# Four reorderings in a two-block network: sums of squares, first panels, first FFN, expert step and tail

## The chip, the cores and the metric

One core of a Trainium2 chip runs the whole program in one launch. The metric is device time in microseconds (us) of that launch. Three runs of the kernel before took 1523.67, 1529.24 and 1532.47 us; the median is 1529.24.

## The reference, cut to what matters

Everything is fp32, with 256 tokens of width 1024. The first block has two layers. The even layer is a norm, `h @ w_in + b`, a gated spatial mix and a gated convolution of 31 taps, and an output projection that is added to `x`. The odd layer is a norm, QKV, dilated attention and an output projection. After each comes an FFN. The second block has three mixers, one projection, and a mixture of experts.

```
def rms_norm(x, g):
    return x * rsqrt(mean(x * x, axis=-1) + EPS) * g
def conv_ffn(x, norm_g, w_up, conv_w, conv_b, w_down):
    u = causal_dwconv(rms_norm(x, norm_g) @ w_up, conv_w, conv_b)   # 3 taps
    gate, val = split(u, 2)
    return x + (silu(gate) * val) @ w_down                          # 2816 wide
def expert(xi, e):              # 32 experts, top 2 of one group for each token
    return (silu(xi @ w_gate[e]) * (xi @ w_up[e])) @ w_down[e]      # 512 wide
# logits of the router: rms_norm(x) * (1 + scale) + shift, times 1024 x 36
# result: x + gate_f * (sum over the chosen experts of weight * expert(h))
```

## The kernel before, in words

Activations lie transposed: 8 tiles (KD) of 128 channels x 256 tokens. Weights come as a stream of panels, each giving one output tile of 128 channels (512 KB), through a ring of four slots that SyncE (SP) loads. All engines work from programs written out by hand and are tied by semaphores; nothing is planned at run time.

**Panels.** The first 16 (the even `w_in`) are multiplied as plain fp32 (`linear`, `product`, L711). From panel 16 on each weight is split in two halves: ScalarE (ACT) writes `w_hi` (L1472, in the FFN loops L1478), then VectorE (DVE, L1908) or, for every fourth panel, GpSimd (POOL, L1875) writes `w_lo`, and TensorE (PE) does three products for each of the 8 tiles (L692 to L694). DVE's and POOL's `w_lo` read two tensors in SBUF.

**Opening.** PE waits for `x` and the columns, sums the squares (`stream_sum`, L731: ones times `sq`), ACT takes Ln and Exp, DVE writes `h = x * gain * rs` (L1939), and then four pairs of panels follow, each with one modulation step (`modulation`, L907, with a 1 MB `ada` load). DVE's convolution (124 taps) runs from the first gate tile (`gate_tile`) on.

**Projections.** `project` does eight panels; after each from the third on it sums the squares of an `x` tile two back, 128x256 against ones. DVE adds each result to `x` (`residual`), ACT squares it. In the third projection `route(m)` stands in that place: the router's logits of a tile (L772) and its squares against one column of ones (L774).

**First FFN.** One pass of the loop is 4 panels. ACT applies tap 0 from PSUM (`tap0`, L1543), DVE taps 1 and 2 (L1981, L1990); for j = 1 and 3 ACT does Silu (L1560) once DVE has freed the bank of the panel before, DVE multiplies (L1997) and splits the product (`hid_hi` L1967, `hid_lo` L1971). After each j ACT writes the `w_hi` of the panel four ahead. In the first FFN the panel of j = 3 is the one whose `w_lo` POOL writes; in the second it is another.

**Expert step** (`moe_step`, 32 times, 6 MB of weights each, three sets of buffers that SP fills as `half_used`, C and E come). PE's order is: gate and up, k = 0 to 7 (L1404, L1408, in groups of 4), signal C; `moe_combine` of the expert before (L1374); four transposes (L1420, L1422), signal D; `moe_gather` for an expert four ahead (L1364); down (L1431), signal E. Between these, ACT does Silu (L1853) and DVE the product (L2599) after C and before the transposes; DVE copies the transposed rows (L2601) after D and before down; ACT and DVE split the result after E (L1858, L2606), which the next combine needs.

**Tail.** PE reads a flag and branches, combines the last expert, signals `y`; DVE adds 8 tiles to `x` (L2617); SP stores them in two halves.

Of the kernel before, what the change touches and what calls it, by code (L numbers as in the profile page):

```python
# [29 lines left out]
P = 128  # L30
# [152 lines left out]
def program(nc, A, out):  # L183
# [3 lines left out]
    with ctx:  # L187
# [275 lines left out]
        xc0 = a.take(KH * T).rearrange("p (k t) -> p k t", k=KH)  # L463
        vt0 = a.take(NT * HALF).rearrange("p (c f) -> p c f", c=NT)
# [28 lines left out]

        TURNS = ((0, 0), (1, 0), (0, 1), (1, 1))
# [11 lines left out]
        def _(sp):  # L506
# [153 lines left out]
            sp.wait_ge(stored, 32)  # L660


        @block.tensor
        def _(pe):
# [100 lines left out]
            def route(m):  # L765
# [4 lines left out]
                for c in range(NT):  # L770
                    tokens = slice(c * P, (c + 1) * P)
                    pe.matmul(mixbank(0)[:, c * 36:(c + 1) * 36], x[:, m, tokens], wsmall[:, m, 16:52],  # L772
                              start=m == 0 and c == 0, stop=m == KD - 1, skip_group_check=True)
                    mm = pe.matmul(mixbank(0)[:, 72 + c:73 + c], sq[:, m, tokens], K["ones"][:, 0:1], start=False,  # L774
                                   stop=m == KD - 1, skip_group_check=True)
                if m == KD - 1:
                    mm.then_inc(ev("logits_ready"), 1)

# [15 lines left out]
            def project(rows, first=False):  # L794

                if first:
# [3 lines left out]
                for m in range(2, KD):  # L800
# [120 lines left out]
            seen(act_tile, 2)  # L921
            pe.wait_ge(consts_loaded, 48)
            for m in range(KD):
                stream_sum([m])
            for pair in range(4):
                linear(h, 2, first=pair == 0)
                if pair == 0:
# [440 lines left out]
            def moe_combine():  # L1368
# [7 lines left out]
                return mm  # L1376
# [10 lines left out]
            def moe_step(it, s):  # L1387
# [8 lines left out]
                for k in range(KD):  # L1396
# [1296 lines left out]
```

## Time and profile before

| | |
|---|---|
| profiled execution, own time | 1524.76 us |
| its span, first to last instruction | 1522.6 us |
| median of three runs | 1529.24 us |
| PE busy | 1445.0 us, 95% |
| DVE, ACT, POOL busy | 50%, 38%, 19% |
| mean granted clock of TensorE | 0.992 |

A busy PE says only that matmuls were in its pipeline. In the page's forty slices (38 us each) the DMA engines are at 0.9 or more in the last twelve, at 421 to 427 GB/s until the last one: these are the expert steps. The first slices show DMA busy too, since the first panels, constants and modulation weights arrive together. Between them DMA is at half and PE at 0.9.

### The profile page before, as it was taken

To read this page: it belongs to the slowest core of one execution; us is meant where nothing else is said; L and a number is where in the kernel's file an instruction comes from. 1 tells how busy PE (TensorE), PEld (TensorE's weight loads), DVE (VectorE), ACT (ScalarE), POOL (GpSimd) and SP (SyncE) were. 2 spreads that over 40 slices of the span, in tenths; PEclk is the share of its full clock that TensorE was granted. 3 is DMA by queue.
4 is the path that set the end of the run, shared out by engine and by line. 5 is a ranking of instruction groups with operands and counts; after the bars stand their busy time and mean duration, and the time that the engine had idled before them with its cause. 6 is when DMAs were issued, how large, how long until landed. Compare 5 with 4: busy or idle time off the path is not lost.

```text
span 1522.6 us, 28468 instructions
## 1 busy us (share of the span) xinstructions
PE 1445.0 (95%) x11258; PEld 1208.2 (79%) x11258; DVE 765.3 (50%) x1406; ACT 572.7 (38%) x930; POOL 286.1 (19%) x118
## 2 busy tenths in 40 slices
PE   7988999999989999999999999998999999989896
PEld 5867999999948999998999888998566566555554
DVE  4954888648574888635463546644122222212122
ACT  3255555445354555437663126344111111111111
POOL 0001222212201122225863003772000000000000
PEclk9999999999999999999999999999999999999998
DMA  8684545664443555643543213668999999999995
GB/s 315 238 306 164 166 165 166 196 246 153 153 180 97 186 185 175 212 154 111 181 139 98 84 42 111 207 208 338 427 425 422 427 423 425 427 426 425 424 426 219
DMA packets 72097, 375.82 MB, mean 247 GB/s; under 512 B 8128, under 2 KB 8384, under 8 KB 49984
## 3 DMA queue, kind: packets, MB, share of 16 engines
q1 hardware_dynamic: 72000, 374.43, 65.3%
q8 instruction: 73, 1.20, 0.3%
q14 instruction: 24, 0.20, 0.0%
HBM read 373.35 MB, written 1.05 MB: 246 GB/s over the span
## 4 chain that ended last, share of the span: by engine, by line
PE 61%; issue 19%; SPq 7%; DMA 6%; DVE 5%; ACT 1%; POOL 1%; POOLq 0%; DVEq 0%; ACTq 0%
PE lin L692 9%; PE lin L693 8%; PE lin L694 8%; PE stat L1431 4%; PE mixp L1404 4%; PE mixp L1408 4%; DMA moe_low<-in_experts 4%; SPq L609 4%; PE lin L711 2%; PE stat L1364 2%; PE lin L1374 1%; DMA moe_high<-in_experts 1%; PE stat L692 1%; PE mixp L692 1%; PE mixp L693 1%
## 5 line engine op out<-in xcount | busy, mean ns | idle before, releaser
L692 PE MATMUL lin<-r_hi,w_hi 128*128 128x256 f32 x1464 | 425.4, 291 | 10.5 <-POOL w_lo L1875 5.1
L693 PE MATMUL lin<-r_lo,w_hi 128*128 128x256 f32 x1464 | 415.5, 284 | 0.0
L694 PE MATMUL lin<-r_hi,w_lo 128*128 128x256 f32 x1464 | 415.4, 284 | 0.0
L692 PEld LDWEIGHTS lin<-r_hi,w_hi 128*128 128x128 f32 x1464 | 282.0, 193 | 20.3 <-POOL w_lo L1875 6.7
L693 PEld LDWEIGHTS lin<-r_lo,w_hi 128*128 128x128 f32 x1464 | 282.3, 193 | 0.8
L694 PEld LDWEIGHTS lin<-r_hi,w_lo 128*128 128x128 f32 x1464 | 282.1, 193 | 0.0
L1875 POOL TENSOR_TENSOR w_lo<-ring,w_hi 128x1024 fp32r<-128x1024 f32 x43 | 110.7, 2575 | 560.4 <-ACT w_hi L1478 297.3
L1879 POOL TENSOR_TENSOR w_lo<-ring,w_hi 128x1024 fp32r<-128x1024 f32 x71 | 175.1, 2484 | 191.0 <-ACT w_hi L1472 190.9
L1908 DVE TENSOR_TENSOR w_lo<-ring,w_hi 128x1024 fp32r<-128x1024 f32 x129 | 161.6, 1257 | 85.8 <-ACT w_hi L1478 65.5
L1478 ACT ACTIVATE w_hi<-ring 128x1024 fp32r<-128x1024 f32 x124 | 129.7, 1049 | 57.3 <-PE mixp L694 49.1
L1472 ACT ACTIVATE w_hi<-ring 128x1024 fp32r<-128x1024 f32 x119 | 124.1, 1050 | 34.2 <-PE lin L694 16.7
L2599 DVE TENSOR_TENSOR moe_low<-moe_low,mixp 128x256 f32<-128x256 f32 x32 | 13.5, 422 | 207.7 <-ACT moe_low L1853 207.7
L1853 ACT ACTIVATE moe_low<-mixp 128x256 f32<-128x256 f32 x32 | 12.3, 385 | 221.9 <-PE mixp L1408 221.9
L711 PE MATMUL lin<-h,ring 128*128 128x256 f32 x400 | 89.5, 380 | 3.0 <-DVE h L1939 3.0
L711 PEld LDWEIGHTS lin<-h,ring 128*128 128x128 f32 x400 | 75.0, 190 | 16.4 <-issue 6.7
L2606 DVE SCALAR_TENSOR_TENSOR e_y_lo<-stat,moe_high,e_y_hi 128x512 fp32r<-128x512 f32 x32 | 24.0, 751 | 117.3 <-ACT e_y_hi L1858 117.3
L1431 PE MATMUL stat<-moe_high,moe_low 128*64 128x512 f32 x352 | 80.4, 598 | 0.0
L1560 ACT ACTIVATE sgf<-ub 128x256 f32<-128x256 f32 x44 | 18.4, 418 | 119.1 <-DVE ub L1990 119.1
L1404 PE MATMUL mixp<-moe_low,h 128*64 128x256 f32 x352 | 53.4, 382 | 6.6 <-DMA moe_low<-in_experts 4.0
L1404 PE MATMUL mixp<-moe_low,cat 128*64 128x256 f32 x352 | 53.4, 382 | 5.2 <-DMA moe_low<-in_experts 2.8
L1431 PEld LDWEIGHTS stat<-moe_high,moe_low 128*64 128x64 f32 x352 | 23.2, 136 | 40.7 <-issue 37.8
L1858 ACT ACTIVATE e_y_hi<-stat,moe_high 128x512 fp32r<-128x512 f32 x32 | 22.0, 687 | 88.1 <-PE stat L1431 88.1
(477 smaller groups left out, 2719.6 us busy)
## 6 DMA issues: line engine op xcount, KB each, us to landing
ring<-in_panels SPq DMA_DIRECT2D x272, 512.0 KB, 4.0
moe_low<-in_experts SPq DMA_DIRECT2D x64, 1024.0 KB, 22.8
moe_high<-in_experts SPq DMA_DIRECT2D x22, 2048.0 KB, 24.8
aring<-in_ada SPq DMA_DIRECT2D x24, 1024.0 KB, 6.0
ring<-in_experts SPq DMA_DIRECT2D x20, 1024.0 KB, 26.9
moe_high<-in_experts SPq DMA_DIRECT2D x20, 1024.0 KB, 22.0
cst<-in_experts SPq DMA_DIRECT2D x10, 1280.0 KB, 24.0
sq<-in_experts SPq DMA_DIRECT2D x10, 1024.0 KB, 29.5
```

Of the source, the lines that this page charges most:

```text
L609: sp.dma_start(dst[s][:, 4 * half:4 * half + 4, :].rearrange("p k f -> p (k f)"), A["experts"][e, part, :, half * 2048:(half + 1) * 2048]. ...
L692: pe.matmul(o, w_hi[:, slot, c], r[0], start=start, stop=False, skip_group_check=True)
L693: pe.matmul(o, w_hi[:, slot, c], r[1], start=False, stop=False, skip_group_check=True)
L694: return pe.matmul(o, w_lo[:, slot, c], r[0], start=False, stop=stop, skip_group_check=True)
L711: mm = pe.matmul(lin[b][:, 0:T], w[:, i, :], rhs[:, i, :], start=i == 0, stop=i == k - 1)
L1404: pe.matmul(o[:, 0:T], lhs, gate_weights(slot, k)[:, half * T:(half + 1) * T], start=k == 0, stop=k == KD - 1, skip_group_check=True)
L1431: mm = pe.matmul(statbank(1)[64 * half:64 * half + 64, :], e_hidT[:, k % 2, k // 2, :], down_weights(slot, k, half), start=k == 0, stop=k ...
L1472: act.activation(w_hi[:, n % RING, :], ring[:, n % RING, :], ACT.Copy).then_inc(w_hi_ready, 1)
L1478: act.activation(w_hi[:, n % RING, :], ring[:, n % RING, :], ACT.Copy).then_inc(w_hi_ready, 1)
L1875: pool.tensor_tensor(w_lo[:, POOL_SLOT, :], ring[:, POOL_SLOT, :], w_hi[:, POOL_SLOT, :].bitcast(F32), ALU.subtract).then_inc(w_split_pool, 1)
L1879: pool.tensor_tensor(w_lo[:, n % RING, :], ring[:, n % RING, :], w_hi[:, n % RING, :].bitcast(F32), ALU.subtract).then_inc(w_split_pool, 1)
L1908: dve.tensor_tensor(w_lo[:, n % RING, :], ring[:, n % RING, :], w_hi[:, n % RING, :].bitcast(F32), ALU.subtract)\
```

## The change

- *Sums of squares.* In each of three projections DVE adds the squares of tiles 1 to 5 into tile 0 (`residual`), and PE sums three tiles (0, 6, 7) after the last panel. `route` keeps its logits for each tile, one panel apart, and sums squares for three tiles.
- *First panels.* The first pair uses `h_raw = x * gain`, and its two outputs are multiplied by `rs` afterwards (`first_gate_tile`). Four matmuls on zeros (`warm`) precede the sums. Each modulation step stands one pair later.
- *First FFN.* For j = 3 ACT writes `w_hi` ahead of Silu.
- *Expert step.* Combine and gather stand between k = 3 and k = 4.
- *Tail.* `y` is signalled after each half of the combine, DVE takes the tiles in the order 0, 1, 4, 5, 2, 3, 6, 7, and SP stores four pairs.

```diff
+        h_raw = cat
+        warm = cv0[:, 0:2, :].rearrange("p k t -> p (k t)")
+        OUT_ORDER = (0, 1, 4, 5, 2, 3, 6, 7)
@@ SP, tail
-            for half in range(2):
-                sp.wait_ge(ev("x_out"), 4 * half + 4)
-                sp.dma_start(out[:, 4 * half:4 * half + 4, :], x[:, 4 * half:4 * half + 4, :]).then_inc(stored, 16)
+            for n in range(0, KD, 2):
+                m = OUT_ORDER[n]
+                sp.wait_ge(ev("x_out"), n + 2)
+                sp.dma_start(out[:, m:m + 2, :], x[:, m:m + 2, :]).then_inc(stored, 16)
@@ PE, route(m)
+                if m >= KD - 2:
+                    pe.wait_ge(ev("squares_summed"), 3 * SQUARE_SUMS)
+                    for k in ((0, m) if m == KD - 2 else (m,)):
+                        for c in range(NT):
                            mm = pe.matmul(mixbank(0)[:, 72 + c:73 + c], sq[:, k, c * P:(c + 1) * P], K["ones"][:, 0:1],
                                           start=False, stop=m == KD - 1, skip_group_check=True)
+            def summed_squares(n):
+                pe.wait_ge(ln_done, seen.now(ln_done))
+                pe.wait_ge(ev("squares_summed"), n * SQUARE_SUMS)
+                seen(sq_ready, KD - 2)
+                for k in (0, KD - 2, KD - 1):
+                    if k:
+                        pe.wait_ge(sq_ready, seen(sq_ready))
+                    mm = pe.matmul(stat[:, 0, :], K["ones"], sq[:, k, :], start=k == 0, stop=k == KD - 1, skip_group_check=True)
+                mm.then_inc(sums_ready, 1)
                seen(ln_done)
@@ PE, project
-                    if m >= 2 and first:
-                        route(m - 2)
-                    elif m >= 2:
-                        stream_sum([m - 2])
-                for m in (KD - 2, KD - 1):
-                    if first:
-                        route(m)
-                    else:
-                        stream_sum([m])
+                        for tile in (() if m == 2 else range(3) if m == 3 else (m - 1,)):
+                            route(tile)
+                if first:
+                    route(KD - 1)
+                else:
+                    summed_squares(len(squares_from))
@@ PE, opening
+            pe.wait_ge(act_tile, 1)
+            for _ in range(4):
+                pe.matmul(lin[3][:, :], warm[:, 0:P], warm, start=True, stop=True, skip_group_check=True)
             for pair in range(4):
-                linear(h, 2, first=pair == 0)
-                modulation(statbank(1), pair, 1)
+                linear(h_raw if pair == 0 else h, 2, first=pair < 2)
+                if pair:
+                    modulation(statbank(1), pair - 1, 1)
             linear(h, 4)
+            modulation(statbank(1), 3, 1)
@@ PE, moe_step
                     if k == 3:
                         mm.then_inc(half_used, 1)
+                        if not first:
+                            pe.wait_ge(M["yb"], it * 8 + s)
+                            pe.wait_ge(M["placed"], it * 16 + 2 * s)
+                            moe_combine()
+                        pe.wait_ge(M["sel"], it * 2 + (quad + 2))
+                        pe.wait_ge(M["hgT"], it * 8 + (s + 4))
+                        moe_gather(quad + 1, s % QUAD, statbank(0))
                 mm.then_inc(M["C"], 1)
-                if not isinstance(it, int) or it * 8 + s > 0:
-                    pe.wait_ge(M["yb"], it * 8 + s)
-                    pe.wait_ge(M["placed"], it * 16 + 2 * s)
-                    moe_combine()
                 pe.wait_ge(M["hid"], it * 8 + (s + 2))
                 pe.wait_ge(M["selw"], it * 8 + (s + 1))
...
                 mm.then_inc(M["D"], 1)
-                pe.wait_ge(M["sel"], it * 2 + (quad + 2))
-                pe.wait_ge(M["hgT"], it * 8 + (s + 4))
-                moe_gather(quad + 1, s % QUAD, statbank(0))
                 pe.wait_ge(M[f"d_loaded{slot}"], loads * (48 if slot == 2 else 16))
                 pe.wait_ge(M["dT"], it * 8 + (s + 2))
@@ ACT, opening, j == 0
+                    act.wait_ge(bank_free[0], 1)
+                    act.activation(sg0[:, j, :], sg0[:, j, :], ACT.Sigmoid, bias=col("b_in", 12)).then_inc(act_step, 1)
@@ ACT, ffn
+                        early = j == 3 and (panels.n + j) % RING == POOL_SLOT
+                        if early:
+                            split_hi_loop(panels.n + j + RING, it)
                         if j % 2 == 1:
                             panels.taken(j - 1, it)
                            act.activation(sgf[:, j // 2, :], ub[:, j - 1, :], ACT.Silu).then_inc(silu_done, 1)
-                        split_hi_loop(panels.n + j + RING, it)
+                        if not early:
+                            split_hi_loop(panels.n + j + RING, it)
@@ PE, moe_combine(done=None), after each j of four
+                    if done is not None and j % 2 == 1:
+                        mm.then_inc(done, 1)
@@ DVE, tail
-            dve.wait_ge(M["y"], 1)
-            for m in range(KD):
+            for n, m in enumerate(OUT_ORDER):
+                if n % 4 == 0:
+                    dve.wait_ge(M["y"], n // 4 + 1)
@@ DVE, residual(count, nth, gate)
+                    if 2 <= m < KD - 1:
+                        dve.wait_ge(sq_ready, squares_from[nth] + m)
+                        if m >= 3:
+                            dve.wait_ge(ev("squares_summed"), nth * SQUARE_SUMS + m - 2)
+                        dve.tensor_tensor(sq[:, 0, :], sq[:, 0, :], sq[:, m - 1, :], ALU.add).then_inc(ev("squares_summed"), 1)
@@ DVE, opening
+            for k in range(KD):
+                dve.tensor_scalar(h_raw[:, k, :], x[:, k, :], col("even_norm", k), None, ALU.mult).then_inc(h_ready, 1)
+            def first_gate_tile():
+                for j, dst in ((0, sg0[:, 0, :]), (1, hc0[:, 0, PADC:])):
+                    b = panels.done(j)
+                    dve.tensor_tensor(dst, lin[b][:, 0:T], rs[:, 0, :], ALU.mult).then_inc(bank_free[b], 1)
+                panels.advance(2)
+                dve.wait_ge(bank_free[b], panels.free[b])
+                dve.wait_ge(act_step, 1)
+                link(dve.scalar_tensor_tensor(hc0[:, 0, PADC:], hc0[:, 0, PADC:], col("b_in", 8), sg0[:, 0, :], ALU.add, ALU.mult))
```

## Rows read from the trace of the kernel before

**Rows 1.** Windows, experts: length, busy PE, PEld, DVE, ACT, POOL; PEclk, DMA share, GB/s.
```profile
1350.00:1400.00 50.00, 45.09 (x368) 26.35 (x366) 8.98 (x23) 6.12 (x13) 0.00 (x0) 1.00 1.01 425
```
**Rows 2.** Chain of waits, combines of steps 20 and 32: start, us, what.
```profile
1325.10 1.14 PE lin L1374 x16
...
1504.15 1.15 PE lin L1374 x16
```
**Rows 3.** Timeline of PE, first expert step: start, us, engine, line, what [idle before].
```profile
1065.39 0.65 PE L1404 MATMUL mixp<-moe_low,cat 128*64 128x256 f32 x4
...
1071.92 0.60 PE L1408 MATMUL mixp<-moe_high,cat 128*64 128x256 f32 x4
1073.46 0.44 PE L1420 MATMUL mixp<-cst,moe_low 128*128 128x128 f32 x2 [0.94 <-DVE moe_low L2599]
```
**Rows 4.** Timeline of DVE, first expert step.
```profile
1072.99 0.42 DVE L2599 TENSOR_TENSOR moe_low<-moe_low,mixp 128x256 f32<-128x256 f32 x1 [7.58 <-ACT moe_low L1853]
1074.16 0.42 DVE L2601 COPY moe_low<-mixp 128x256 f32<-128x256 f32 x1 [0.75 <-PE mixp L1422]
```
**Rows 5.** Timeline of PE, an expert step that waits for nothing.
```profile
1164.55 0.39 PE L1374 MATMUL lin<-e_place,e_y_hi 64*128 64x256 f32 x2
...
1165.70 0.44 PE L1420 MATMUL mixp<-cst,moe_low 128*128 128x128 f32 x2
...
1166.11 0.36 PE L1364 MATMUL stat<-e_sel,h_tm_hi 128*128 128x256 f32 x1
...
1167.24 3.65 PE L1431 MATMUL stat<-moe_high,moe_low 128*64 128x512 f32 x16
1170.72 0.60 PE L1404 MATMUL mixp<-ring,cat 128*64 128x256 f32 x4
```
**Rows 6.** Timeline of DVE, the lower half of the expert's result.
```profile
1171.66 0.75 DVE L2606 SCALAR_TENSOR_TENSOR e_y_lo<-stat,moe_high,e_y_hi 128x512 fp32r<-128x512 f32 x1 [3.67 <-ACT e_y_hi L1858]
```
**Rows 7.** Timelines of PE and DVE, the tail.
```profile
1514.24 0.58 PE L1374 MATMUL lin<-e_place,e_y_hi 64*128 64x256 f32 x2 [3.82 <-issue]
...
1516.36 3.23 DVE L2617 SCALAR_TENSOR_TENSOR x<-lin,mod,x 128x256 f32<-128x256 f32 x8 [4.42 <-PE lin L1374]
```
**Rows 8.** Timeline, the opening.
```profile
7.41 5.29 PE L731 MATMUL stat<-sq,cst 128*128 128x256 f32 x16 [7.41 <-ACT sq L1491]
...
15.71 7.14 PE L711 MATMUL lin<-h,ring 128*128 128x256 f32 x32 [3.02 <-DVE h L1939]
```
**Rows 9.** Timeline of PE, third projection, two neighbours in `route`.
```profile
1046.49 0.36 PE L774 MATMUL mixp<-cst,sq 128*128 128x1 f32 x2
1046.71 0.39 PE L772 MATMUL mixp<-wsmall,x 128*128 128x36 f32 x2
```
**Rows 10.** Windows, ten passes of the first FFN's loop; columns as in rows 1.
```profile
154.10:279.90 125.80, 120.72 (x982) 118.35 (x981) 108.71 (x171) 64.53 (x101) 26.61 (x11) 1.00 0.51 167
```
**Rows 11.** Timeline of POOL, one `w_lo` in the first FFN and one in the second.
```profile
217.02 2.66 POOL L1875 TENSOR_TENSOR w_lo<-ring,w_hi 128x1024 fp32r<-128x1024 f32 x1 [9.91 <-ACT w_hi L1478]
...
569.82 2.42 POOL L1875 TENSOR_TENSOR w_lo<-ring,w_hi 128x1024 fp32r<-128x1024 f32 x1 [9.14 <-ACT w_hi L1478]
```
**Rows 12.** Timeline of ACT, first FFN: tap 0 of j = 3, and `w_hi` for POOL.
```profile
212.61 0.55 ACT L1543 ACTIVATE ub<-lin,colp 128x256 f32<-128x256 f32 x1
...
215.89 1.04 ACT L1478 ACTIVATE w_hi<-ring 128x1024 fp32r<-128x1024 f32 x1
```
**Rows 13.** Timeline of DVE, first FFN; last row: in QKV.
```profile
213.73 0.28 DVE L1967 CAST hid_hi<-sgf 128x256 f32 x1
213.93 1.22 DVE L1908 TENSOR_TENSOR w_lo<-ring,w_hi 128x1024 fp32r<-128x1024 f32 x1
...
215.46 0.41 DVE L1971 TENSOR_TENSOR hid_lo<-sgf,hid_hi 128x256 f32 x1
...
217.58 2.25 DVE L1967 CAST hid_hi<-sgf 128x256 f32 x1 [0.16 <-DVE sgf L1997]
...
351.35 2.62 DVE L2141 TENSOR_TENSOR mixers<-mixers 128x256 f32<-128x256 f32 x1
```

More of the change, by code:

```diff
@@ L794, in project @@
             def project(rows, first=False):
+                squares_from.append(seen.now(sq_ready))
                 if first:
@@ L925, in _ @@
             for pair in range(4):
-                linear(h, 2, first=pair == 0)
-                if pair == 0:
+                linear(h_raw if pair == 0 else h, 2, first=pair < 2)
+                if pair == 1:
                     pe.wait_ge(silu_done, seen(silu_done))
-                modulation(statbank(1), pair, 1)
+                if pair:
+                    modulation(statbank(1), pair - 1, 1)
             linear(h, 4)
+            modulation(statbank(1), 3, 1)
             v_taken = list(panels.free)
@@ L1366, in moe_gather, with moe_combine @@
                 mm.then_inc(M["A"], 1)
-            def moe_combine():
+            def moe_combine(done=None):
                 for j in range(4):
@@ L1437, in moe_last @@
                 pe.wait_ge(M["placed"], 2 * e + 2)
-                moe_combine().then_inc(M["y"], 1)
+                moe_combine(M["y"])
             for e in range(E):
@@ L1575, in _ @@
             for j in range(4):
-                take(sg0[:, j, :], ACT.Sigmoid, bias=col("b_in", 12 + j))
-                panels.advance(1)
+                if j == 0:
+                    act.wait_ge(bank_free[0], 1)
+                    act.activation(sg0[:, j, :], sg0[:, j, :], ACT.Sigmoid, bias=col("b_in", 12)).then_inc(act_step, 1)
+                    seen(act_step)
+                    panels.advance(2)
+                else:
+                    take(sg0[:, j, :], ACT.Sigmoid, bias=col("b_in", 12 + j))
+                    panels.advance(1)
             for j in range(4):
@@ L1939, in scale_stream, with residual @@
                     dve.scalar_tensor_tensor(h[:, k, :], x[:, k, :], gain(k), rs[:, 0, :], ALU.mult, ALU.mult).then_inc(event, 1)
-            def residual(count, gate=None):
+            def residual(count, nth, gate=None):
                 for m in range(count):
@@ L2043, in modulations @@
                 dve.tensor_tensor(out, bank[:, 0:16].rearrange("p (i j) -> p i j", i=4), bias, ALU.add).then_inc(mod_read, 1)
-            for half in range(2):
-                dve.memset(hc0[:, 2 * half:2 * half + 2, 0:PADC], 0.0).then_inc(act_tile, 1)
+            dve.memset(warm, 0.0).then_inc(act_tile, 1)
+            dve.memset(hc0[:, :, 0:PADC], 0.0).then_inc(act_tile, 1)
             dve.wait_ge(act_tile, 2)
             dve.wait_ge(consts_loaded, 48)
+            for k in range(KD):
+                dve.tensor_scalar(h_raw[:, k, :], x[:, k, :], col("even_norm", k), None, ALU.mult).then_inc(h_ready, 1)
             scale_stream(lambda k: col("even_norm", k), h_ready)
             taps, last = [0] * KH, [0] * KH
+            def first_gate_tile():
+                for j, dst in ((0, sg0[:, 0, :]), (1, hc0[:, 0, PADC:])):
+                    b = panels.done(j)
+                    dve.tensor_tensor(dst, lin[b][:, 0:T], rs[:, 0, :], ALU.mult).then_inc(bank_free[b], 1)
+                panels.advance(2)
+                dve.wait_ge(bank_free[b], panels.free[b])
+                dve.wait_ge(act_step, 1)
+                link(dve.scalar_tensor_tensor(hc0[:, 0, PADC:], hc0[:, 0, PADC:], col("b_in", 8), sg0[:, 0, :], ALU.add, ALU.mult))
             def gate_tile(j):
@@ L2078, in centre @@
                 dve.wait_ge(centred, n)
-            gate_tile(0)
+            first_gate_tile()
             convolve((0,), 16)
@@ L2130, in _ @@
                 lower_tiles(KH + half + 1, slice(2 * half, 2 * half + 2), 2)
-            residual(8)
+            residual(8, 0)
             ffn(0)
@@ L2189, in _ @@
             split_lo(OUT1 + 4)
-            residual(8)
+            residual(8, 1)
             ffn(1)
```

15 lines of the change are left out of this document (8 added, 7 removed).

## The prediction

> **What bounds the kernel now.** I read the windows first. In the expert steps the DMA engines are at 1.01 and 425 GB/s, PE is busy 45 of 50 us, and the granted clock is 1.00 although PE pauses in each step [rows 1]. So the last part looks bound by transfers. The chain of waits says more. Steps 20 and 32 combine 179.05 us apart, 14.92 us per step [rows 2], with waits for expert weights between them. But an earlier step waits for nothing and is shorter. From its combine to the next step's first matmul are 1170.72 - 1164.55 = 6.17 us [rows 5], and gate and up are 15 groups in 1071.92 - 1065.39 = 6.53 us, 0.435 each, 16 in 6.96 [rows 3], with 0.05 at the change: 13.18 us. PE is thus faster than the transfers by 1.74 us in each step; it enters with three experts loaded, lives on them for some 17 steps, and only then waits. The end is the transfers' end plus one tail, and the reader is to see that there are two ceilings close together: 14.92 for DMA, 13.18 for PE with everything hidden.
>
> Ahead of the experts PE sets the pace in opening and projections: the neighbours of `route` follow each other at 0.22 us [rows 9]. In the first FFN POOL's `w_lo` comes each 9.91 + 2.66 = 12.57 us, in the second each 9.14 + 2.42 = 11.56 [rows 11]; in ten passes of the first PE is idle 5.1 us and DVE 17 [rows 10].
>
> All sums are made against the profiled execution, 1524.76 us, which is its span of 1522.6 and 2.16 around it. The median of the runs shown, 1529.24, lies 4.5 above it.
>
> **Expert step.** Combine and gather are moved, not removed, and no load or other DMA is added. What counts is what they hid. In the order before, the combine covers Silu and product, and the gather covers DVE's copy. The first step, which has no combine, shows the bare first wait: the last group starts at 1071.92, hands over at 1072.35 (0.43 later), and the transposes start at 1073.46, so 1.11 us [rows 3], ended by DVE's product at 1072.99 + 0.42 = 1073.41 [rows 4]. The second: the copy starts 0.70 after the transposes and takes 0.42 [rows 4]; with the same 0.05 to PE that the product shows, down starts 1.17 after the transposes. Before, transposes and gather fill 1167.24 - 1165.70 = 1.54 [rows 5].
>
> The new step: gate and up 7.01, combine 1165.70 - 1164.55 = 1.15, gather 1167.24 - 1166.11 = 1.13, wait 1.11, transposes and copy 1.17, down 1170.72 - 1167.24 = 3.48 [rows 3 to 5]: 15.05 us, 1.87 more than 13.18. In the middle of gate and up the combine needs DVE's lower half of the last result; that is done at 1171.66 + 0.75 = 1172.41 [rows 6], 1.69 after the step's start at 1170.72 [rows 5], while k = 3 ends 3.5 after it, so nothing waits there. Behind PE's two new waits stand the transposes and down, and behind these the next step; ACT and DVE have nothing else on the path. C comes 2.3 us later, so SP issues the second halves 2.3 later, and E's loads too. They have over two steps (30 us) before use, so this is covered. The price of a step lies between 0 (both waits covered by something I don't see) and 1.87 + 0.3 (PE changes its tile shape twice more, and the 0.05 of such a change may be more elsewhere). I take 1.87: each part is a row of the same instructions.
>
> The result is that PE needs 15.05 us where transfers need 14.92. PE no longer catches up with them, the three loaded experts buy nothing, and the steps are bound by PE from the first to the last: 13.9 for the first (no combine) and 31 x 15.05 = 466.55, together 480.45. Before, from 1065.39 [rows 3] to the end of the last down, 1504.15 + 1.15 + 1.54 + 3.48 = 1510.3 [rows 2, 5], it was 444.9. Growth: 35.5 us.
>
> **Opening.** The sums run at 5.29/16 = 0.33 us an instruction, the first pair at 7.14/32 = 0.223 [rows 8]. TensorE's granted clock is 1.00 over both, so the record doesn't show why; the first matmuls after rest are slow, and `warm` puts these ahead of 7.41. Then the sums end at 7.41 + 16 x 0.223 = 10.98 and the raw pair starts there instead of at 15.71, 4.7 earlier. DVE's eight scalings run while ACT squares. `rs` is then needed for the second pair, 7.1 later, and has 4 us for Ln, Exp and the first `h`. DVE has two more multiplications (0.4 each) ahead of the convolution. I take -4.6; bounds -3.0 (only the norm's gap goes, 15.71 - 12.70) and 0 (convolution or loads hold what follows), nearest to the first. The modulation steps are moved, same count; their loads come at the same times and are wanted a pair later, which hides them.
>
> **Sums of squares.** One sum is two instructions, 2 x 0.223 = 0.45. Of eight, five stood between panels and the last three after the last panel, beside the wait for the last tile's square; three stay there. Five times 0.45 is -2.2 in each of two projections, -4.4. DVE's five adds (0.42, as its product in rows 4) lie beside PE's panel of 11.56/4 = 2.9 us [rows 11], in which DVE has one `w_lo` of 1.22 [rows 13] and one add, 1.6 us; if DVE were late instead, the gain would go, so 0 to -2.7 each. In the third, four column matmuls per tile at 0.11 each [rows 9] are 0.44, for five tiles 2.2; part of it stood after the last panel, where the last tile's square is waited for. I take -1.9 to the start of the experts, bounds -1.0 and -2.2, and -1.3 for the expert loads, which start at the last panel.
>
> **First FFN.** The rows promise 12.57 - 11.56 = 1.01 us on ten passes. ACT would write `w_hi` for POOL right after tap 0, at 213.16 and not at 215.89 [rows 12], 2.7 us earlier, and PE's idle time [rows 10] would go. I don't believe in the gain. DVE is busy 10.9 of 12.6 us of a pass [rows 10], and what it still waits for is ACT's Silu and `w_hi` of j = 1, which wait for DVE in turn; its cast takes 2.25 instead of 0.28 because POOL's subtraction runs over it, from 217.02 to 219.68 [rows 11, 13]. POOL now starts 0.09 after `w_hi` ends; with the early one it asks at 213.16 + 1.04 + 0.09 = 214.29. DVE's own `w_lo` holds from 213.93 to 215.15, so POOL ends near 217.5, and what stands over it is `hid_lo` at 215.46 [rows 13]. In QKV such an operation, two inputs from SBUF, took 2.62 while POOL had its `w_lo` (the last row of its group) [rows 13]. So `hid_lo` ends near 217.75 instead of 215.87: a stall of 1.9 us replaces one of 1.97. The time of a pass stays, and PE then waits for DVE's `w_lo` instead. I take -0.6; bounds -11 (ten passes and the end) and +5 (POOL comes first and holds DVE's `w_lo`, half a us more in each pass).
> The Trainium skill, SBUF — State Buffer, "SBUF: two separate sides", says the pair of ports that the two engines share is locked exclusively, for a DVE operation with two SBUF inputs as well, and that the one that comes first keeps it for its whole instruction. By that rule `hid_lo` is blocked and the edit gives nothing; if only casts were blocked, it would give about 10 us. The 2.62 us row agrees with the rule.
>
> **Tail.** The combine takes 1516.36 - 1514.24 = 2.12 us; DVE may start after half, -1.05 [rows 7]. DVE's eight adds (3.23) stay. The last store follows the last add, 1516.36 + 3.23 = 1519.6, with half the bytes, and ends 3.0 later; with a quarter I take -0.55, between 0 and -1.2. The two more DMA issues on SP lie beside the adds. Together -1.6. Below it: 1522.6 - 1510.3 = 12.3 becomes 10.7.
>
> **Sum.** The experts start at 1065.39 - 4.6 - 4.4 - 0.6 - 1.9 = 1053.9. With 480.45 the last down ends at 1534.3, with 10.7 the span is 1545.0, and with 2.16 the time is 1547.2: 22.4 above the profiled execution, 1.2% above the median.
>
> **Rivals.**
> *Transfers stay the bound (faster).* If the new waits cost under 0.8 us a step, PE stays below 14 and DMA sets the end: everything moves by 4.6 + 4.4 + 0.6 + 1.3 = 10.9 and the tail by 1.6, so about 1512. For it: DMA is at 1.01 throughout, and in the later steps PE has pauses at the half-loads that the moved work could fill. Against: the bare wait of 1.11 alone, in the first step, is already more. It turns at a step of 14.3 us, where time equals the old. 8%.
> *The waits are partly covered.* Step between 14.3 and 14.8: 1524 to 1539. Nothing in the rows covers them. 11%.
> *The first FFN does gain.* 10 us less, 1537 to 1538. For it: rows 10 and 11. Against: rows 13. 13%.
> *What is ahead gives nothing (the change does part of what it says).* Loads or DVE hold the opening and the projections: +9, 1556. The POOL order of the first FFN: +5, 1552. Together 8%.
> *Forecast*, 1542 to 1552: 60%.
>
> The time is that of the forecast, 1547. The range of 1535 to 1555 takes in the gain of the first FFN and part of the covered waits, and of the other side most. Under 0.5% of 1529 (7.6 us, about what a measurement of this kernel can tell from no change; three runs spread over 9): faster is the first rival, 8%; same, within 1521.6 to 1536.9, is half of the second, 6%; slower 86%.
>
> **What would show it.** In the profile after: the pitch of L1374 near 15.05 us in every step and no wait for expert DMA on PE; waits of PE for L2599 near 0.9 and for L2601 near 0.8, 31 or 32 times each; DMA below 1.00 in the experts; the first L711 near 11.0; the third projection's end and the loads 10 us earlier; POOL's pitch still near 12.5 in the first FFN, with a long `hid_lo` instead of a long cast; DVE's last adds starting 1 us after the combine. I am wrong if L1374's pitch is 14.9 with waits for DMA, or if POOL's pitch falls to 11.6.

## The result

The changed kernel takes 1554.55 us (median of 4 runs, 1553.31 to 1555.55), the kernel before 1528.47 (4 runs, 1523.67 to 1532.47): ratio 1.0181, 95% interval 1.0156 to 1.0207. The forecast was 1547 us in a range of 1535 to 1555. Direction and cause hold; the forecast is 7.5 us short, and taken from 1529.24 us, the median that it knew, the ratio makes 1556.9, just above the range. The profiled execution took 1553.31 us, 28.6 more than the one of before, where the sum had 22.4.

The stretch of the experts grew, with both waits that the prediction named. TensorE's waits from 1060 to 1540 us of the changed kernel (engine, line <- whom it waited for: us in total, times, longest); nothing else is in the answer:

```profile
PE mixp L1450 <- DVE moe_low L2654: 30.1, 32, 0.9
PE stat L1458 <- DVE moe_low L2656: 19.5, 32, 0.6
```

L2654 is VectorE's product and L2656 its copy. There is no wait for an expert's weights left. Against [rows 1], the same 50 us now (DMA share and GB/s are the last two columns; before 1.01 and 425; the prediction wanted the share below 1.00, and only the GB/s show the change):

```profile
1350.00:1400.00 50.00, 45.36 (x364) 29.07 (x363) 8.97 (x23) 5.41 (x12) 0.00 (x0) 1.00 1.00 411
```

One step on TensorE, by its timeline (start, busy us, line, operation), which answers to [rows 3, 5]:

```profile
1162.61 0.63 PE L1431 MATMUL mixp<-moe_low,h 128*64 128x256 f32 x4
...
1166.19 0.39 PE L1400 MATMUL lin<-e_place,e_y_hi 64*128 64x256 f32 x2
...
1167.33 0.38 PE L1390 MATMUL stat<-e_sel,h_tm_hi 128*128 128x256 f32 x1
...
1168.48 0.65 PE L1431 MATMUL mixp<-moe_low,h 128*64 128x256 f32 x4
...
1171.55 0.60 PE L1435 MATMUL mixp<-moe_low,h 128*64 128x256 f32 x4
1173.09 0.44 PE L1450 MATMUL mixp<-cst,moe_low 128*128 128x128 f32 x2 [0.94 <-DVE moe_low L2654]
1173.37 0.38 PE L1452 MATMUL mixp<-cst,moe_low 128*128 128x128 f32 x2
1174.35 3.65 PE L1458 MATMUL stat<-moe_high,moe_low 128*64 128x512 f32 x16 [0.61 <-DVE moe_low L2656]
1177.81 0.63 PE L1431 MATMUL mixp<-ring,cat 128*64 128x256 f32 x4
```

From start to start 15.20 us; the forecast was 15.05. Taken apart: gate and up 3.58 + 3.07 + 0.43 = 7.08 (forecast 7.01), combine 1.14, gather 1.15, first wait 1173.09 - 1171.98 = 1.11 (forecast 1.11), transposes and copy 1.26 (forecast 1.17), down 3.46.

The opening, on TensorE. The sums run at 0.23 us an instruction instead of 0.33 [rows 8], and the raw pair starts at 10.91 where 10.98 was said and 15.71 was before. The old code's sums vary: 5.12 us in all in f1, 5.29 in the kernel before, 6.34 in e2 and 6.67 in f2:

```profile
1.46 5.17 PE L945 MATMUL lin<-mixers 128*128 128x512 f32 x8 [1.46 <-DVE mixers L2089]
7.38 3.69 PE L738 MATMUL stat<-sq,cst 128*128 128x256 f32 x16 [0.74 <-ACT sq L1518]
10.91 7.07 PE L718 MATMUL lin<-cat,ring 128*128 128x256 f32 x32
```

The whole balance, from the two profiled executions: first expert step 1065.39 to 1057.30 (-8.1, forecast -11.5); from there to the end of the last down 444.9 to 485.5 (+40.6, forecast +35.5); behind it 12.3 to 8.7 (-3.6, forecast -1.6). Together +28.9 in the span.

### The profile page after: what moved, and what is told of

Same layout as the page of the kernel before. It is cut to its first block, busy times and chain, and to the rows that moved or that the text cites. A ratio compares the mean times of both kernels' runs of the same rounds, so it can differ in the third digit from the quotient of the medians.

```text
span 1551.5 us, 28444 instructions
## 1 busy us (share of the span) xinstructions
PE 1458.8 (94%) x11226; PEld 1228.4 (79%) x11226; DVE 774.8 (50%) x1431; ACT 570.4 (37%) x930; POOL 292.6 (19%) x118
## 3 DMA queue, kind: packets, MB, share of 16 engines
HBM read 373.35 MB, written 1.05 MB: 241 GB/s over the span
## 4 chain that ended last, share of the span: by engine, by line
PE 83%; DVE 9%; ACT 3%; issue 3%; DMA 1%; DVEq 0%; POOL 0%; ACTq 0%; SPq 0%
PE lin L699 10%; PE lin L701 10%; PE lin L700 10%; PE stat L1458 8%; PE mixp L1431 7%; PE mixp L1435 7%; PE lin L718 5%; PE stat L1390 3%; PE lin L1400 2%; PE stat L699 1%; PE mixp L699 1%; PE stat L700 1%; PE mixp L700 1%; PE stat L701 1%; PE mixp L701 1%
## 5 line engine op out<-in xcount | busy, mean ns | idle before, releaser
L1912 POOL TENSOR_TENSOR w_lo<-ring,w_hi 128x1024 fp32r<-128x1024 f32 x43 | 116.6, 2712 | 542.3 <-ACT w_hi L1505 284.8
L1916 POOL TENSOR_TENSOR w_lo<-ring,w_hi 128x1024 fp32r<-128x1024 f32 x71 | 175.7, 2494 | 194.2 <-ACT w_hi L1499 194.1
L2654 DVE TENSOR_TENSOR moe_low<-moe_low,mixp 128x256 f32<-128x256 f32 x32 | 13.5, 421 | 261.6 <-ACT moe_low L1890 261.6
L1890 ACT ACTIVATE moe_low<-mixp 128x256 f32<-128x256 f32 x32 | 12.3, 384 | 275.8 <-PE mixp L1435 275.8
L718 PE MATMUL lin<-h,ring 128*128 128x256 f32 x368 | 83.8, 385 | 0.0
L718 PEld LDWEIGHTS lin<-h,ring 128*128 128x128 f32 x368 | 70.1, 193 | 12.6 <-issue 3.4
L1458 PEld LDWEIGHTS stat<-moe_high,moe_low 128*64 128x64 f32 x352 | 27.7, 136 | 51.9 <-issue 51.9
L1570 ACT ACTIVATE ub<-lin,colp 128x256 f32<-128x256 f32 x88 | 48.6, 553 | 24.2 <-DVE hid_lo L2014 19.7
```

What stands on the lines that cost most here:

```text
L718: mm = pe.matmul(lin[b][:, 0:T], w[:, i, :], rhs[:, i, :], start=i == 0, stop=i == k - 1)
L1458: mm = pe.matmul(statbank(1)[64 * half:64 * half + 64, :], e_hidT[:, k % 2, k // 2, :], down_weights(slot, k, half), start=k == 0, stop=k ...
L1912: pool.tensor_tensor(w_lo[:, POOL_SLOT, :], ring[:, POOL_SLOT, :], w_hi[:, POOL_SLOT, :].bitcast(F32), ALU.subtract).then_inc(w_split_pool, 1)
L1916: pool.tensor_tensor(w_lo[:, n % RING, :], ring[:, n % RING, :], w_hi[:, n % RING, :].bitcast(F32), ALU.subtract).then_inc(w_split_pool, 1)
```

## The experiments

### The step's order alone, from both sides

e1_old_step is the changed kernel with

```
                     if k == 3:
                         mm.then_inc(half_used, 1)
-                        if not first: ... moe_combine()
-                        ... moe_gather(quad + 1, s % QUAD, statbank(0))
                 mm.then_inc(M["C"], 1)
+                ... moe_combine()
 ...
                 mm.then_inc(M["D"], 1)
+                ... moe_gather(quad + 1, s % QUAD, statbank(0))
```

> The changed kernel with the expert step alone put back to the order of before (combine between the last gate/up group and the transposes, gather between the transposes and down). Theory: the step's order costs everything. In the old order TensorE's own work is 13.18 us per expert and the transfers set 14.92, so the stretch of the experts takes as long as before (1504.15 - 1065.39 from the first group to the last combine but one), but starts at 1057.3 as in the changed kernel, and the new tail ends 3.7 us sooner after the last down group: span 1522.6 - 8.1 - 3.7 = 1511, time about 1513 (1510 to 1517). Rival A: the step is long for another reason than the order (operand shapes, clock), the time stays near 1550. Rival B: the transfers of the experts don't start sooner with a shorter front, and only the tail's gain comes through: 1521 to 1525.

e2_only_step makes the opposite edit in the kernel before.

> The kernel before with the new expert step alone. Theory: two waits uncovered, a pitch of 15.20 us as in the changed kernel. From the first group at 1065.4 to the last down group 482.0 us as there (1057.3 to 1539.3), then the old tail's 15.8: span 1563, time about 1565 (1560 to 1570), with 32 TensorE waits for VectorE's product and 32 for its copy of the turned hidden rows. Rival (the step's loss came with the other edits, such as a clock that falls earlier): 1530 to 1550.

Measured: e1 1511.10 us (4 runs), ratio to before 0.9901 (0.9875 to 0.9927); e2 1569.94, ratio 1.0275 (1.0247 to 1.0302). So the order of the step costs 43 us whether the rest of the change is there or not, and the rest gains 15. The traces say it with less scatter: from the first group of the first step to the start of the last down are 441.4 us in the kernel before and 441.3 in e1, 482.0 in the changed kernel and 482.0 in e2. The times of e1 and e2 lie in the expected ranges. e1 is also faster than both kernels of this case. Its waits from 1060 to 1500 us are those of the kernel before, on expert weights:

```profile
PE mixp L1431 <- DMA moe_low<-in_experts: 7.1, 6, 1.7
PE mixp L1431 <- DMA modrow<-in_experts: 6.1, 4, 2.0
PE mixp L1431 <- DMA moe_high<-in_experts: 4.8, 4, 1.3
```

### One moved part at a time

e3_gather_back puts only the gather back, e4_combine_back only the combine (each half of the diff above).

> The changed kernel with only the gather of the next quad put back between the transposes and down; the combine stays between groups 3 and 4. Theory: the copy of the turned rows is covered again, and only the wait of the transposes for VectorE's product (1.11 us) is left: TensorE's own step is 13.18 + 1.11 + 0.06 = 14.35 us, below the 14.92 of the transfers, so that this one wait costs nothing: time about 1513, as with the whole old order, pitch 14.9 again set by the transfers. Rival: the later second half of gate/up frees the weight slots later, so that the transfers can't keep their pitch: 1520 to 1535, with a pitch of 15.1 to 15.5. The price of each moved part is then about half of the whole.

> The changed kernel with only the combine put back between the last gate/up group and the transposes; the gather stays between groups 3 and 4. Theory: only the wait of the down groups for the copy (1.17 to 1.26 us from the transposes) is left: TensorE's own step is 13.18 + 1.2 = 14.4 us, below 14.92, so the time is about 1513 again. Together with the run that puts the gather back it tells a threshold (each free alone, both 37 us) from a sum (each about 18 us: 1530). Rival: as there, 1520 to 1535, since the slots come free later.

Measured: e3 1521.76 (10 runs), ratio 0.9972 (0.9958 to 0.9986); e4 1519.09 (7 runs), ratio 0.9957 (0.9935 to 0.9978). Both expectations of 1513 missed, by 9 and 6 us, though the waits are the ones named: e3 has only the first, e4 the second (beside one of 0.9 us in its first step). Neither waits for weights at any step, so the rival, transfers that can't keep their pitch, is out.

```profile
PE mixp L1447 <- DVE moe_low L2654: 30.1, 32, 0.9
```

```profile
PE stat L1458 <- DVE moe_low L2656: 19.4, 32, 0.6
PE mixp L1450 <- DVE moe_low L2654: 0.9, 1, 0.9
```

Why they missed is in one line per kernel. It is the row of the down matmuls among the instructions of their source line, and its last two times are the first and the last start. In order: before, e1, e3, e4, changed kernel.

```profile
L1431 PE MATMUL stat<-moe_high,moe_low x352: 592/592/644, 1075.0 to 1509.8; 128*64 128x512 f32 x176
```

```profile
L1458 PE MATMUL stat<-moe_high,moe_low x352: 592/592/644, 1062.5 to 1497.2; 128*64 128x512 f32 x176
```

```profile
L1458 PE MATMUL stat<-moe_high,moe_low x352: 592/592/644, 1062.3 to 1509.9; 128*64 128x512 f32 x176
```

```profile
L1458 PE MATMUL stat<-moe_high,moe_low x352: 592/592/643, 1064.9 to 1508.2; 128*64 128x512 f32 x176
```

```profile
L1458 PE MATMUL stat<-moe_high,moe_low x352: 592/592/643, 1067.9 to 1542.4; 128*64 128x512 f32 x176
```

The last matmul starts 3.1 us after the first of its group, so the 31 steps take 431.7, 431.6, 444.5, 440.2 and 471.4 us: 13.93, 13.92, 14.34, 14.20 and 15.21 each. The pitch expected for e3 was 14.35. It was held against the wrong number: 14.92 is the pitch of the late steps, when the three experts loaded ahead are used up, but over all 31 steps the transfers need only 13.93 each. What TensorE's step has above 13.93 is paid 31 times, what it has below is free. So one wait costs 0.42 or 0.28 us a step (12.9 and 8.6 us), both together 1.28 (39.8): neither nothing up to 14.92 nor half each.

### The tail, and an experiment on the place of code

f1_tail_only has the edits of the tail in the kernel before: `moe_combine(done)`, `OUT_ORDER`, four stores.

> The kernel before with the new tail alone (two increments in the last combine, output tiles in the new order, four stores). In the changed kernel the last down group to the end took 12.2 us against 15.8 before; of these 3.7 us some 2.3 are a pause of TensorE between the last e_y_lo and its first combine matmul, in which the trace of before shows a transfer of queue q14, kind instruction, and that of the changed kernel none. Theory A: the pause comes from TensorE's code of the tail (the branch past the loop, then a block that isn't loaded), goes with the place of that code, and this place is moved by edits anywhere ahead of it, not by the tail's edit: here the pause and the q14 transfer stay, and only the order of adds and stores gains: 1.3 to 1.6 us, time 1525. Theory B: the tail's edit itself takes the pause away: 3.7 us, time 1522.8.

Measured: 1528.60 (10 runs), ratio 0.9999 (0.9980 to 1.0018), which shows no gain; the trace does. From the start of the last down to the end of the span are 14.5 us instead of 15.8. The pause stayed (start, busy, line, tiles, idle time before and what ended it):

```profile
1516.16 0.75 DVE L2608 SCALAR_TENSOR_TENSOR e_y_lo<-stat,moe_high,e_y_hi 128x512 fp32r<-128x512 f32 x1 [3.67 <-ACT e_y_hi L1860]
1518.91 0.48 PE L1375 MATMUL lin<-e_place,e_y_hi 64*128 64x256 f32 x2 [3.52 <-issue]
```

g2_pad_before then adds nothing but waits that are already met:

```
             seen(act_tile, 2)
+            for _ in range(64):
+                pe.wait_ge(act_tile, 1)
             pe.wait_ge(consts_loaded, 48)
```

> The kernel before with 64 waits on an event long passed, added on TensorE ahead of its first work, where it idles until 7.4 us: nothing but the place of all later code of TensorE moves. If the pause of 2.3 us in the tail (with a transfer of kind instruction on q14) goes with the place of the code, it can vanish or grow here, and the passes of the second FFN, 11.55 us in four kernels and 11.45 in two others with the same loop, can change too. If they go with the edits, all stays: 2.3 us pause, 11.55 us. Time 1524 to 1530 in both cases.

Its one run took 1528.44 us. GpSimd's first `w_lo` starts 3.6 us later in it, though the first sums start only 0.2 later; in f2, without the waits, that `w_lo` is 2.7 late as well, so this isn't shown to be their doing. But the pause of the kernel before [rows 7, 3.82 us] is gone:

```profile
1518.26 0.75 DVE L2608 SCALAR_TENSOR_TENSOR e_y_lo<-stat,moe_high,e_y_hi 128x512 fp32r<-128x512 f32 x1 [3.67 <-ACT e_y_hi L1860]
1519.06 0.39 PE L1376 MATMUL lin<-e_place,e_y_hi 64*128 64x256 f32 x2 [1.57 <-DVE e_y_lo L2608]
```

The transfer of kind instruction is not gone. The DMA view of the kernel before shows it from 1511 to 1515 us:

```profile
q14 instruction: 1, 0.01, 0.7%
```

It lies 6.5 us after the start of the last down there, and 6.5 to 6.7 us after it in f1, e2, g2, f2, f4, e1 and the changed kernel too; the expectation of f1 is wrong in saying that the changed kernel has none. Where there is a pause, the combine starts 0.7 to 1.1 us behind the transfer; where there is none, it has started 1.3 to 1.5 us before it. The Trainium skill, Runtime: NRT & Kernel Launch, "Instruction fetch mechanics", says that a taken branch to a target outside the loaded pages has to wait for a fetch of the target page. The last combine stands behind the loop and a branch. The traces with the pause fit that rule, but no run here shows that the pause is such a wait. What is shown, by g2's one run, is that the pause goes when nothing but the place of TensorE's code is moved.

The pause costs more than its own 2.3 us. Behind it the granted clock is at its lower level, and the combine takes 2.12 us; without it the clock is at the upper level, and it takes 1.26 (1519.06 to 1520.32). The windows of the last combine, the kernel before and g2:

```profile
1514.20:1516.40 2.20, 2.08 (x16) 1.78 (x15) 0.04 (x1) 0.00 (x0) 0.00 (x0) 0.50 0.00 0
```

```profile
1519.00:1520.30 1.30, 1.22 (x16) 1.01 (x16) 0.01 (x1) 0.00 (x0) 0.00 (x0) 1.00 0.05 13
```

So from the start of the last down to the end there are four cases: old tail with the pause 15.8 us (e2: 15.9), old tail without it 12.7 to 12.8 (g2, f2, f4), new tail with it 14.5 (f1), new tail without it 12.2 (the changed kernel, e1, e3). The place of the code is worth 3.1 us with the old tail and 2.3 with the new one; the tail's edit is worth 1.4 with the pause (0.3 of it a pause that is 2.0 long in f1) and 0.6 without. The padding of e1 kept its state:

> The changed kernel with the old order of the expert step and the same 64 waits, added behind the matmuls on zeros. If the place of the code is the cause, the pause in the tail (none without the waits) or the second FFN's pass (11.45 us) can change; if the edits are, neither does. They may delay the first sums by up to 3 us. Time 1509 to 1517.

Measured 1507.68 us (one run), no pause, and the second FFN at 11.45 us a pass as in e1; in g2 it is at 11.55 as in the kernel before. So these 64 waits don't move the 0.1 us a pass. No kernel with the sums alone or the opening alone has the shorter pass, and all with both have it; its cause stays open (about 1 us in all).

### The parts in front

f2_sums_only has the edits of `route`, `project`, `residual` and `summed_squares` alone, f4_open_only those of the opening, both in the kernel before.

> The kernel before with only the five tiles' squares added by VectorE in the three projections. Theory: each of the first two projections ends 2.1 us sooner, the third 1.3, and since the transfers of the experts start when the third projection gives its slots back, all of it comes through: 5.5 us, time 1521 (ratio 0.9965). Rival A: VectorE's adds meet GpSimd's in the third projection and delay TensorE, and the granted clock falls sooner behind it: 3 to 4 us, time 1523. Rival B: nothing arrives, as the transfers are the bound: 1526.5.

> The kernel before with only the new opening (matmuls on zeros ahead, first panels from the tiles without the norm). Theory: VectorE's convolution starts 4.5 to 5 us sooner, project 0 starts 5.0 us sooner, and that comes through to the transfers of the experts: time 1521.5 (ratio 0.9967). Rival: the sooner start is lost at the next wait for panels or for the adaptive rows' transfer: 1524 to 1526.5.

Measured: f2 1519.98 (8 runs), ratio 0.9958 (0.9935 to 0.9981), that is -6.4 us; f4 1517.98 (5 runs), ratio 0.9928 (0.9904 to 0.9953), -11.0 (by its median against the 1526.45 of the kernel before beside it, -8.5). By the times alone f2's interval, 2.9 to 9.9 us, hardly shuts out its rival B, as the pause is missing there. The traces show the gains: GpSimd's third `w_lo` starts 36.97 us after its first in the kernel before and 34.80 in f2, its 27th and 28th, on both sides of the second projection's end, are 21.1 us apart in all kernels without the edit and 19.0 in all with it, and from the first panel of the third projection to the transposes of the routing are 31.14 and 29.79 us. The stretch of the experts is as long as before in both (441.7 us), so what is gained ahead of it arrives. In f4's trace the first `w_lo` of GpSimd starts 5.0 us sooner (94.28 for 99.24). Neither f2 nor f4 shows the tail's pause, which is 3.1 us that neither edit earned; with it the expectations are -8.6 and -8.1, inside both intervals (f4: 7.2 to 14.7).

g1_no_warm is e1 without

```
-            for _ in range(4):
-                pe.matmul(lin[3][:, :], warm[:, 0:P], warm, start=True, stop=True, skip_group_check=True)
```

> The changed kernel with the old order of the expert step, without the four matmuls on zeros ahead of the first sums. In the changed kernel those sums are 3.69 us long at 7.38 us, before 5.29 us. Theory: without the zeros the sums take 5.29 us again and the first panels start 1.6 us later; the other 3.2 us of the opening's 4.8 are the panels that no longer wait for the norm, and stay: 1.6 to 2 us slower than with the zeros (1511.1), time 1513. Rival: the first panels run at half clock too, 3 us and more.

Measured: 1511.17 (4 runs), ratio 0.9896 (0.9872 to 0.9920), against e1's 0.9901. Inconclusive for the 1.6 us. The profiled execution, the slowest of the four (1516.35), has sums of 6.60 us instead of 3.69; the first panels take 7.07 us as with the zeros, so the rival isn't seen. By all traces the zeros spare between 1.4 us (f1's 5.12) and 3.0 (f2's 6.67):

```profile
8.45 6.60 PE L738 MATMUL stat<-sq,cst 128*128 128x256 f32 x16 [8.45 <-ACT sq L1516]
```

### The first FFN

f3_ffn_old is e1 with `w_hi` behind the Silu again:

```
-                        early = j == 3 and (panels.n + j) % RING == POOL_SLOT
-                        if early:
-                            split_hi_loop(panels.n + j + RING, it)
 ...
-                        if not early:
-                            split_hi_loop(panels.n + j + RING, it)
+                        split_hi_loop(panels.n + j + RING, it)
```

> The changed kernel with the old order of the expert step, and besides with ScalarE's early copy of w_hi in the FFN loops put back behind the Silu. Theory from the trace of the changed kernel: the FFN's pass goes back from 12.45 to 12.57 us and the second's from 11.45 to 11.55, nine passes each, and GpSimd's steps from 3.23 to 2.66 us: 0.12 x 10 + 0.1 x 10 = 2.3 us, and some 1 to 2 us at the loops' ends: time 1513.5 to 1515 against 1511.1. My forecast ahead of the result had 0.6 us for this edit: then 1511.7. Rival: the passes stay 12.45 long, and what shortened them was another edit.

Measured: 1514.50 (4 runs), ratio 0.9909 (0.9877 to 0.9940), which e1's interval overlaps. The traces are finer: from GpSimd's last `w_lo` ahead of the FFN to its first behind it 290.94 - 128.52 = 162.4 us, in e1 288.94 - 128.91 = 160.0. So the edit gains 2.4 us in this pair; in all traces this stretch is 158.8 to 160.1 us with the edit and 161.8 to 162.5 without. The lock that the prediction argued is there. In the changed kernel GpSimd's subtraction is longer and lies over `hid_lo`, which now takes the 2.2 us that the cast took [rows 13]. VectorE's own `w_lo` has run from 205.11 to 206.33 when GpSimd's asks at 205.37, so the 3.23 us, for 2.4 elsewhere, most likely hold a wait for it too:

```profile
205.37 3.23 POOL L1912 TENSOR_TENSOR w_lo<-ring,w_hi 128x1024 fp32r<-128x1024 f32 x1 [9.22 <-ACT w_hi L1505]
...
206.64 2.24 DVE L2014 TENSOR_TENSOR hid_lo<-sgf,hid_hi 128x256 f32 x1
...
217.82 3.22 POOL L1912 TENSOR_TENSOR w_lo<-ring,w_hi 128x1024 fp32r<-128x1024 f32 x1 [9.22 <-ACT w_hi L1505]
```

The Trainium skill, SBUF — State Buffer, "SBUF: two separate sides", holds here too: the exclusive lock moved the stall to another two-input operation, where a lock on casts alone would have freed the pass. What the sum had wrong is TensorE's own wait, which it passed on whole from GpSimd to VectorE; it fell by half, from 5.1 to 2.6 us, and the 2.5 fit the gain of 2.4. In f3 it waits 8 times for GpSimd's `w_lo` between 150 and 280 us; in the changed kernel that row is gone, and a smaller one for VectorE stands there:

```profile
PE lin L699 <- POOL w_lo L1908: 5.1, 8, 0.7
```

```profile
PE lin L699 <- DVE ub L2033: 2.6, 6, 0.4
```

### The clock ahead of the experts

g4_keep_warm is the changed kernel with

```
-            for g in range(3):
+            for g in (0, 1, 2, 0, 1, 2, 0):
                 pe.matmul(lin[g][:, :], e_turned[:, 0:P], cst[:, 0:512], start=True, stop=False, ...)
 ...
                 .then_inc(ev("ranks_ready"), 1)
+            for g in (0, 1, 2, 0):
+                pe.matmul(lin[g][:, :], e_turned[:, 0:P], cst[:, 0:512], start=True, stop=False, ...)
```

> The changed kernel, new expert step included, with more matmuls on zeros while TensorE waits for the routing: four behind the first three, four behind the rank sums (the same zeros into the same banks). In the changed kernel the granted clock is at its lower level for 10.2 us there, and the 32 gathers of the first quad run at a pitch of 0.21 us instead of 0.12. Theory: the stretch of the experts is bound by TensorE in this order, so that a first group that starts 2 to 3 us sooner ends the kernel 2 to 3 us sooner: time 1551.5. Rival A: the clock falls all the same, and nothing changes: 1554.5. Rival B: the zeros delay the rank sums, 1 us slower: 1555.5.

Measured: 1551.14 (4 runs), ratio 1.0158 (1.0133 to 1.0182), 3.5 us below the changed kernel's, with intervals that overlap. The same stretch in windows, first the changed kernel, then g4 (span of the window, PE busy, ..., granted clock, DMA share, GB/s):

```profile
1036.00:1057.30 21.30, 17.25 (x94) 14.57 (x92) 15.12 (x63) 8.47 (x18) 0.00 (x0) 0.76 0.89 361
```

```profile
1036.00:1057.30 21.30, 21.23 (x120) 15.04 (x120) 15.15 (x63) 8.56 (x18) 0.00 (x0) 1.00 0.88 352
```

The clock stays at its upper level. From the first transposes of the routing to the first expert step are 1057.21 - 1039.79 = 17.4 us instead of 1057.30 - 1038.87 = 18.4: the theory's 2.2 us in the gathers, less the 1.2 by which the zeros delay the rank sums, which was rival B. The trace shows 1.0 us of gain in that stretch; the rest of the 3.5 isn't shown, and the two profiled executions are of the same length, 1553.30 and 1553.31 us, as g4 reached the routing 0.9 us later.

## Why the prediction was right in kind and short in size

**The bound, right.** Transfers were the bound of the experts before, TensorE is after: waits for weights gone, 411 GB/s for 425, and e1 brings the old waits back.

**Expert step, right as a mechanism, mis-sized.** The step that failed is the term 15.05 us. It is 15.20. Of the missing 0.15, 0.07 is the change of tile shape in the middle of gate and up, for which only one 0.05 was in the sum, and 0.09 the copy, taken 0.70 + 0.42 + 0.05 after the transposes and measured 1.26. The prediction named the first as an upper bound of 0.3 and then took none of it; 31 times 0.15 is 4.7 of the 5.1 us by which the stretch of the experts is longer than forecast. The span is 6.5 us longer than the sum: +5.1 here, +3.4 ahead of it, -2.0 behind it.

**Front, right for the code, not for this execution.** The forecast was that the experts start 11.5 us sooner. In e1 and e3, whose front is the same, they start at 1052.85 and 1052.7, 12.5 and 12.7 sooner; in the changed kernel's trace 8.1. Up to the end of the third projection the changed kernel is 10.1 us ahead (1048.94 to 1038.87); the routing behind it takes 18.4 us for 16.5. The clock is one cause. Two windows of the changed kernel and the same of e1 show it below 1.00 in the first and not in the second:

```profile
603.00:790.00 187.00, 186.18 (x1475) 181.75 (x1474) 89.41 (x146) 104.77 (x156) 100.97 (x41) 0.99 0.49 156
790.00:1005.00 215.00, 206.74 (x1518) 195.51 (x1517) 113.38 (x134) 81.49 (x107) 72.35 (x29) 0.98 0.36 120
```

```profile
603.00:790.00 187.00, 185.33 (x1478) 180.69 (x1477) 90.52 (x148) 105.54 (x157) 100.89 (x41) 1.00 0.48 157
790.00:1005.00 215.00, 207.32 (x1545) 196.40 (x1544) 112.92 (x136) 82.82 (x109) 74.94 (x31) 1.00 0.37 126
```

Then comes the longer fall ahead of the experts (0.76 above). The sum had no term for the clock. e1's four runs give its size: 1508.1 and 1509.3 us at a mean granted clock of 0.993 and 0.990, 1512.9 and 1513.5 at 0.986 and 0.985. But no run took it alone, and it isn't all: of the 4.4 us by which e1's experts start sooner, 1.3 lie from 958 to 1017 us, where the adds of VectorE and the subtractions of GpSimd interleave in another way, and the clock falls once behind a wait of 1.9 us for VectorE.

Such a race also divides kernels with the old front. f1 has the same program up to the tail as the kernel before, and its trace runs level with it until 948 us. Then both engines ask for their next operation within 0.02 us. First the kernel before, then f1:

```profile
948.18 2.93 POOL L1879 TENSOR_TENSOR w_lo<-ring,w_hi 128x1024 fp32r<-128x1024 f32 x1 [0.78 <-ACT w_hi L1472]
948.20 0.69 DVE L2460 TENSOR_TENSOR arena<-arena,cst 128x512 f32<-128x512 f32 x1
```

```profile
948.20 2.35 POOL L1881 TENSOR_TENSOR w_lo<-ring,w_hi 128x1024 fp32r<-128x1024 f32 x1 [0.77 <-ACT w_hi L1474]
948.22 2.88 DVE L2462 TENSOR_TENSOR arena<-arena,cst 128x512 f32<-128x512 f32 x1
```

In the first GpSimd's operation is the longer one, in f1 VectorE's, with 2.88 us. There TensorE waits 3.2 us for it instead of 1.0, and the first expert step starts at 1070.1, 4.7 us later. e2 (1069.5) and g2 go f1's way, the rest go the other. So the kernel before, as profiled, was on the lucky side of a tie. Starts of the experts in single traces differ by up to 5 us with the same front, and that e1's 12.5 us come so near to the forecast of 11.5 is in part luck.

By its parts: opening -4.8 at the raw pair (forecast -4.6); sums -2.1 in the first projection and -2.1 in the second (-2.2 each); third projection -0.9 at the last panel (-1.3) and -1.3 at its end (-1.9); first FFN -2.4 (-0.6), the way that TensorE's idle time had spoken for.

**Tail, short by what it took as given.** Of the -3.6, the place of the code is 3.1 and the edit 0.6, or 2.3 and 1.4 if the edit is counted first. [Rows 7] showed the pause as 3.82 us ended by "issue", and the prediction left it as it was. With the pause, halving the combine gives 0.96 us (forecast 1.05): VectorE's adds start 1.16 after it in f1, 2.12 before. The smaller last store gives 0.1 (forecast 0.55): from the last add to the end are 2.9 us for 3.0.

**Rivals.** That transfers stay the bound is out, and so are covered waits: 32 of each, of 0.9 and 0.6. A first FFN worth 10 us is out. The turning point of 14.3 us held roughly: e3 with 14.34 is within 5 us of the kernel before.

## What to carry to other kernels

When work is moved out from between a producer and its consumer, write down the bare latency that it covered; here two moves uncovered 1.1 and 1.3 us, and each costs only what lifts TensorE's whole stretch above the transfers' time. Compare against that time over the whole stretch, buffers filled ahead included, not with the pitch of its late part. And before a difference of a few us is read as an edit's gain, look in both traces at waits ended by "issue", at the granted clock, and at ties between two engines. The change without the new step order, e1, is 1.0% faster than the kernel before (1511.1 us).

## What was not expected of the hardware

64 met waits at TensorE's start removed a pause of 2.3 us in the tail, 1.5 ms later, and with it 0.9 us of a combine that ran at the lower clock. An edit's gain of 3 us can thus be the place of the code, and f2 and f4 had it as a gift. The granted clock falls to its lower level at places that differ between kernels with the same front, and an operation of VectorE takes 0.69 or 2.88 us by a tie within 0.02 us with GpSimd: the first expert step starts at 1052.7, 1052.9, 1054.3 (e4) or 1057.3 us with the new front, at 1065.4, 1069.5 or 1070.1 with the old.
